# Sums of squares gathered on VectorE, rows of x requested ahead of weights, and a later l2 sum in a one-layer trunk kernel

### Which function is being tuned?

```python
h = h + token_mixers(rms_norm(h, norm1_g), ...)   # short conv and gated delta net, q and k l2-normalised
h = h + peer(rms_norm(h, norm2_g), ...)           # product-key experts, 128 x 128
y = rms_norm(h, final_norm_g)

def rms_norm(x, g):
    return x * rsqrt(mean(x * x, axis=-1) + EPS) * g
def l2_norm(x):
    return x * rsqrt(sum(x * x, axis=-1) + EPS)
```

### Which lines change?

Four things are changed. In stage E, the queue issues each row of x before the two weight pieces that it stood behind. For norms 1 and 2, VectorE adds the 16 squared tiles into rst, and TensorE sums rst once with two matmuls; norm 0 is as it was. ScalarE waits for VectorE's additions where it waited for TensorE's sums, and VectorE's and ScalarE's loops of stage E are unrolled. TensorE's l2 sum of the last q/k tile (15) stands behind product 16 instead of ahead of it.

```diff
         def x_again(i):
             for u in range(2):
-                loads(HPE + 2 * i + u, 2)
                 if not isinstance(i, int):
                     sp.wait_ge(S[f"evacuated{u}"], EV_E[u] + i)
                 sp.dma_start(xr[u][:, :], x_in[:, 2 * i + u, :]).then_inc(S[f"xr_in{u}"], 16)
+                loads(HPE + 2 * i + u, 2)
...
         def square(c, k, u):
-            if not (isinstance(k, int) and KD * c + k < 2):
-                act.wait_ge(S["norm_sum"], KD * c + k - 1)
+            if c == 0 and k >= 2:
+                act.wait_ge(S["norm_sum"], k - 1)
+            if c and k >= 2:
+                act.wait_ge(S["sq_added"], (KD - 1) * (c - 1) + max(1, k - 2))
             act.activation(sq[u][:, :], mg[:, k, :], ACT.Square).then_inc(S["norm_sq"], 1)
...
-        def e(i):
-            if not isinstance(i, int):
-                act.wait_ge(S["evacuated1"], EV_E[1] + i)
-                square(1, 2 * i - 1, 1)
-            act.wait_ge(S["evacuated0"], EV_E[0] + i + 1)
-            square(1, 2 * i, 0)
...
+        for k in range(KD):
+            act.wait_ge(S[f"evacuated{k % 2}"], EV_E[k % 2] + k // 2 + 1)
+            square(1, k, k % 2)
...
+        def add_square(c, k):
+            wait("norm_sq", KD * c + k + 1)
+            if k > 1:
+                wait("sq_added", (KD - 1) * (c - 1) + k - 1)
+            if k:
+                dve.tensor_tensor(rst[:, :], sq[0][:, :] if k == 1 else rst[:, :], sq[k % 2][:, :], ALU.add
+                                  ).then_inc(S["sq_added"], 1)
...
-        with loop(dve, 0, KD // 2) as i:
-            for u in range(2):
-                wait(f"xr_in{u}", 16 * i + 16)
-                wait("piece_used", P_E + 4 * i + 2 * u + 2)
-                dve.tensor_tensor(halves(mg[:, 2 * i + u, :]), halves(xr[u][:, :]), both(u), ALU.add
-                                  ).then_inc(S[f"evacuated{u}"], 1)
+        for m in range(KD):
+            u = m % 2
+            wait(f"xr_in{u}", 16 * (m // 2) + 16)
+            wait("piece_used", P_E + 2 * m + 2)
+            dve.tensor_tensor(halves(mg[:, m, :]), halves(xr[u][:, :]), both(u), ALU.add
+                              ).then_inc(S[f"evacuated{u}"], 1)
+            if m:
+                add_square(1, m - 1)
+        add_square(1, KD - 1)
...
-        collect(HPS + 8 * (NG - EARLY), NG - 1)
+        collect(HPS + 8 * (NG - EARLY), NG - 1, lambda d: add_square(2, 2 * d - 1) if d else None,
+                lambda d: add_square(2, 2 * d))
+        add_square(2, KD - 1)
...
+        def whole_sum(c):
+            pe.wait_ge(S["sq_added"], (KD - 1) * c)
+            for half in range(2):
+                last = pe.matmul(aux[:, half, 0:HT], const("ones"), rst[:, half * HT:(half + 1) * HT],
+                                 start=True, stop=True)
+            last.then_inc(S["norm_sum"], 1)
...
+        product(HPA + 2 * H, 0, 0, H, xh, xl, 2)
         l2_sum(2 * H - 1, 1)
-        with loop(pe, H, N_A // 2) as i:
+        product(HPA + 2 * H + 1, 0, 1, H, xh, xl, 2)
+        with loop(pe, H + 1, N_A // 2) as i:
...
         def e(i):
-            first = isinstance(i, int)
-            product(HPE + 2 * i, 0, 0, EV_E[0] + i, xh, xl, 2, merged_ready if first else None)
-            if not first:
-                norm_sum(1, 2 * i - 1, 1)
-            product(HPE + 2 * i + 1, 0, 1, EV_E[1] + i, xh, xl, 2)
-            norm_sum(1, 2 * i, 0, start=first)
+            for u in range(2):
+                product(HPE + 2 * i + u, 0, u, EV_E[u] + i, xh, xl, 2,
+                        merged_ready if isinstance(i, int) and u == 0 else None)
         peel(pe, KD // 2, e)
-        norm_sum(1, KD - 1, 1, stop=True)
+        whole_sum(1)
...
-        values(HPS + 8 * (NG - EARLY), NG - 1, 1, [e - KD // 2 for e in EV_END], last_sums)
-        last_sums(KD // 2)
+        values(HPS + 8 * (NG - EARLY), NG - 1, 1, [e - KD // 2 for e in EV_END])
+        whole_sum(2)
```

More of the change, by code:

```diff
@@ L245, in trunk_program @@
     names = """raw_full0 raw_full1 hi_done lo_done piece_used group_done evacuated0 evacuated1
-        const_in x_in0 x_in1 x_in2 x_in3 norm_sq norm_sum norm_ms norm_root norm_inv norm_step norm_scaled norm_hi norm_lo
+        const_in x_in0 x_in1 x_in2 x_in3 norm_sq sq_added norm_sum norm_ms norm_root norm_inv norm_step norm_scaled norm_hi norm_lo
         conv_step conv_done silu_done pads_set kept_sv0 kept_sv1
@@ L802, in _ @@
         merged_hi(KD - 1)
-        def e(i):
-            if not isinstance(i, int):
-                act.wait_ge(S["evacuated1"], EV_E[1] + i)
-                square(1, 2 * i - 1, 1)
-            act.wait_ge(S["evacuated0"], EV_E[0] + i + 1)
-            square(1, 2 * i, 0)
-        peel(act, KD // 2, e)
-        act.wait_ge(S["evacuated1"], EV_F[1])
-        square(1, KD - 1, 1)
+        for k in range(KD):
+            act.wait_ge(S[f"evacuated{k % 2}"], EV_E[k % 2] + k // 2 + 1)
+            square(1, k, k % 2)
         act.wait_ge(S["piece_used"], P_F)
@@ L942, in norm @@
         def norm(c):
-            wait("norm_sum", KD * (c + 1))
+            wait("norm_sum", KD + c)
             dve.tensor_scalar(halves(ms[:, :]), aux[:, 0:2, 0:HT], 1.0 / D, EPS, ALU.mult, ALU.add
@@ L1800, in hidden, with values @@
                 product(hp + k, 0, k % 2, (ev0, ev1)[k % 2] + k // 2, xh, xl, 2)
-        def values(hp, g, par, ev, after=lambda d: None):
+        def values(hp, g, par, ev):
             pe.wait_ge(S["m_lo"], G2 * g + G2)
@@ L1809, in values @@
                           ("group_done", "piece_used")[x:])
-                after(d)
         hidden(HPU, EV_U[0], EV_U[1])
```

### What does the profiler show before the change?

How to read it: one execution, slowest core, us unless ns; L and a number is a source line. 1 busy time by engine, 2 the same in 40 slices (tenths; PEclk the granted TensorE clock), 3 DMA queues, 4 the chain that set the end, 5 groups by cost and what they waited for, 6 DMA issues and landing times.

```text
span 5707.2 us, 104018 instructions
## 1 busy us (share of the span) xinstructions
PE 5526.0 (97%) x42652; PEld 5442.0 (95%) x42652; DVE 2060.1 (36%) x3017; ACT 737.9 (13%) x1559; POOL 2792.9 (49%) x1576
## 2 busy tenths in 40 slices
PE   8999999999999887999999999999999999999998
PEld 7999999999999787999999999999999999999997
DVE  6943332222520399684332222222222222222223
ACT  3410000011100100684000000000000000000000
POOL 3544334344555343434555555555555555555553
PEclk9999999999999898999999999999999999999999
DMA  3332222223342212455332222222222222222222
GB/s 105 94 93 71 76 68 81 88 91 114 117 154 97 77 63 67 136 172 177 123 110 101 91 99 90 91 101 90 98 92 93 98 90 90 102 90 99 90 94 82
DMA packets 229458, 564.52 MB, mean 99 GB/s; under 512 B 53520, under 2 KB 102928, under 8 KB 224016
## 3 DMA queue, kind: packets, MB, share of 16 engines
q1 hardware_dynamic: 229136, 559.46, 29.4%
HBM read 488.65 MB, written 70.74 MB: 98 GB/s over the span
## 4 chain that ended last, share of the span: by engine, by line
PE 86%; DVE 5%; issue 2%; ACT 0%; DMA 0%; POOL 0%; DVEq 0%; SPq 0%; ACTq 0%; POOLq 0%
PE ps L1497 79%; PE aux L1778 2%; PE aux L1614 2%; PE aux L1517 1%; PE aux L1684 1%; PE aux L1683 0%; DVE sel L1372 0%; DVE ti L1328 0%; DVE mrall L1329 0%; DVE ti L1336 0%; DVE oa L1397 0%; DVE xl L961 0%; DVE tv L1325 0%; DVE sel L1347 0%; DVE posu L1353 0%
## 5 line engine op out<-in xcount | busy, mean ns | idle before, releaser
L1497 PE MATMUL ps<-xh,wh 128*128 128x288 f32 x7968 | 2400.3, 301 | 41.1 <-DVE xl L961 37.2
L1497 PE MATMUL ps<-xl,wh 128*128 128x288 f32 x7968 | 2358.7, 296 | 0.0
L1497 PE MATMUL ps<-xh,wl 128*128 128x288 f32 x7968 | 2349.7, 295 | 4.6 <-issue 4.6
L569 POOL CAST wh<-wr 128x1024 fp32r<-128x1024 f32 x786 | 836.1, 1064 | 2809.4 <-PE ps L1497 1640.2
L571 POOL TENSOR_TENSOR wl<-wr,wh 128x1024 fp32r<-128x1024 f32 x786 | 1956.7, 2489 | 63.0
L1497 PEld LDWEIGHTS ps<-xh,wh 128*128 128x128 f32 x7968 | 1502.3, 189 | 66.8 <-issue 43.7
L1497 PEld LDWEIGHTS ps<-xh,wl 128*128 128x128 f32 x7968 | 1508.1, 189 | 0.0
L1497 PEld LDWEIGHTS ps<-xl,wh 128*128 128x128 f32 x7968 | 1505.3, 189 | 1.8
L1497 PE MATMUL ps<-yh,wh 128*128 128x288 f32 x4608 | 1368.2, 297 | 4.7 <-DVE yl L1427 4.7
L1497 PE MATMUL ps<-yl,wh 128*128 128x288 f32 x4608 | 1360.6, 295 | 0.0
L1497 PE MATMUL ps<-yh,wl 128*128 128x288 f32 x4608 | 1356.0, 294 | 0.0
(11 more groups left out here) (232 smaller groups left out, 2507.7 us busy)
## 6 DMA issues: line engine op xcount, KB each, us to landing
wr<-in_w SPq DMA_DIRECT2D x786, 512.0 KB, 3.3
gates_s<-gbuf SPq DMA_DIRECT2D x12, 3072.0 KB, 12.0
gtile<-gates_s SPq DMA_DIRECT2D x32, 1152.0 KB, 5.7
qkv<-qkv_s SPq DMA_DIRECT2D x9, 768.0 KB, 5.2
hid_s<-gl SPq DMA_DIRECT2D x20, 288.0 KB, 11.9
gl<-hid_s SPq DMA_DIRECT2D x20, 288.0 KB, 4.0
mg<-in_x SPq DMA_DIRECT2D x4, 1152.0 KB, 9.3
qkv_s<-lo SPq DMA_DIRECT2D x16, 288.0 KB, 3.0
```

The costliest lines, as they stand in the source:

```text
L569: pool.tensor_copy(wh[u][:, :, :], wr[u][:, :, :]).then_inc(S["hi_done"], 1)
L1497: mm_ = pe.matmul(ps[slot][:, half, 0:HT], a[w][:, t, :], b[:, k, cols], start=first and t == tiles_[0] and x == 0, stop=last and t == til ...
```

### What were the times without the change?

| | |
|---|---|
| time, median of 3 | 5714.03 us (5710.3 to 5715.08) |
| profiled execution: its own time, its span | 5709.0 us, 5707.2 us |
| granted TensorE clock, mean | 0.982 |
| busy: PE / PEld / POOL / DVE / ACT | 97% / 95% / 49% / 36% / 13% |
| DMA | 99 GB/s mean |
| chain that ended last | PE 86%, DVE 5%, issue 2% |
| one weight piece on GpSimd: cast, subtraction | 1064 ns, 2489 ns |
| one weight piece on the DMA queue, issue to landing | 3.3 us |

### What was expected?

TensorE, busy for 97% of the span where the change acts, was taken to set the pace. Terms 12.0 + 10.3 + 8 + 4 = 34 us took 5714 to 5680 us, range 5670 to 5689.

### Faster or slower?

The edit saved 0.57% of the run time.

| | before | after |
|---|---|---|
| time, median of 5 | 5715.08 us (5710.30 to 5717.28) | 5680.99 us (5679.08 to 5686.81) |
| profiled execution: its own time, its span | 5709.0 us, 5707.2 us | 5680.99 us, 5679.2 us |
| ratio after / before | | 0.9943, 95% interval 0.9928 to 0.9957 |

What follows compares the result with a forecast made beforehand.

Steps and rivals of the forecast that it cites:

- the one named first: Sums of squares out of TensorE's stream: 12.0 us in the output projection, 10.3 us in the last group.
- A row of squares costs 0.86 us of TensorE: Output projection and last group: two rows cost four matmuls, 1.72 us; 14 rows give 12.0 us, 12 rows 10.3 us.
- The last row of x stands behind the weights, and asking for it first gives 8 us: End of output projection: addition starts some 8 us sooner, less 0.9 us for VectorE, plus about 1 us: 8 us.
- the price of VectorE's part: End of output projection: only the last VectorE addition lengthens a chain, by about 0.9 us with its hand-over.
- a gain of 1 us: End of output projection: the sum need not run at half pace, 2.29 us against 1.13 us.
- The end of the kernel gives nothing: Very end: the last addition replaces two or three rows TensorE still had to sum there; nothing counted.
- The last l2 sum gives 4 us, as a new wait for weights takes 6 us of 10: End of q/k part: 10 us of wait and slow summing go; weights behind a store cost 6 us, leaving 4 us.
- Nothing else moves: Rest of the kernel: no term counted; TensorE time taken out comes back whole unless a wait opens elsewhere.
- The way to slower that was named: Both stages: VectorE additions and GpSimd splits stretch each other, weights 3 us late over 30 products, 5770 us; slower 0.02.

### Why the prediction came true in its sum, and where its steps were wrong

The forecast was 5680 us, and 5680.99 us was measured. The main cause is the one named first: sums of squares for two norms stood in the stream of TensorE, which sets the pace, and now do not. With this part of the change alone the kernel took 5679.25 us, 35 us less than before, as much as the whole change. Of these, 25 us are the matmuls themselves: 13.4 us in the output projection (14 products took 179.20 us in place of 192.55) and 11.6 us in the last expert group. That the whole came out within 1 us is luck: three steps were off, and gains and losses of up to 17 us in stages that the prediction held to be unmoved happened nearly to cancel. What was left of them, a loss of 6 us in the traces, was made up by scatter, as the trace of before lies 6 us under its median.

- **A row of squares costs 0.86 us of TensorE.** Too small by a tenth. A product with its row took 13.75 us, and without it 12.80 us, so a row cost 0.95 us. The 0.86 us were half of the time from the first matmul of two rows to the first of the next product. That product's first matmul then took 0.51 us instead of 0.30, and its second started 0.35 us behind it instead of 0.13: these 0.22 us for two rows were not counted. 26 rows gave 25.0 us where 22.3 us were forecast.
- **The last row of x stands behind the weights, and asking for it first gives 8 us.** The wait was read rightly: alone, this part made the kernel 9.3 us faster. But in company with the additions it gave 5.3 us in the trace. The step that failed is the price of VectorE's part: 0.9 us were forecast, and 4.05 us came. Two additions took 3.84 us, while GpSimd split a weight piece, and the one sum of TensorE still ran at half pace (2.29 us) after an idle time of 4.67 us, where a gain of 1 us had been counted. With the row of x alone the last row's sum came after an idle time of 0.71 us and took 1.24 us.
- **The end of the kernel gives nothing.** Right: from the last addition to the reading of the sum 3.8 us passed where it was 4.1 us.
- **The last l2 sum gives 4 us, as a new wait for weights takes 6 us of 10.** The mechanism was there in every line: the weights were asked for at 297.19 us, behind the store, and TensorE waited 6.45 us. The stage gained 3.4 us, and 2.4 us in a second execution. But this part, as the change writes it, made the kernel slower as a whole: with it undone the kernel took 5676.09 us, 5 and 6 us less than the two medians of the changed kernel. The step that failed is one that the prediction did not have. To place the sum one product on, the change wrote two products of TensorE's program out (192 matmuls more), and the loops behind them took longer: the nine chunks of the delta-net stage took 929.6 us in place of 912.9. With the old order in the program of the new length they took 929.9 us; with the new order in a program of the old length 919.4 us, and that kernel took 5672.95 us. So the length or the placement of the program costs 10 of the 17 us: 5.1 us are more idle time of TensorE at the first matmuls of a chunk, and 5.1 us are the price of 10.2 us more at the lower level of its clock (75.1 us of the stage against 64.9 us). The other 6.5 us are the lower level too, 64.9 us against 51.2 us before, and 0.6 us of idle time, worked out to 7.4 us. Why the lower level held longer there was not found, and it is no mark of the new order: with TensorE's program of before and only the rows of x asked for earlier it held for 58.0 us, and the chunks took 916.2 us.
- **Nothing else moves.** Wrong, in the other direction too. With no edit there, the second half of the queries and scores behind norm 1 became 5.4 us shorter (the first half 1.1 us longer) and the expert groups 6.5 us. With the sums of squares alone taken out of TensorE's stream, 2.7 and 5.5 us of this are there. In the queries it is VectorE's pace and not TensorE's program: five waits of TensorE for VectorE's search for the best scores took 47.8 us before, 42.7 us after, and 44.3 us with the sums alone. Why that search took less time was not traced. In the expert groups, the kernel before has 11 gaps of TensorE, 4.6 us in all, in which it waits for nothing that the wait rows show; each ends 1.2 to 1.5 us after a packet of instructions has landed, as in the chunks. After the change there are none, and with the sums alone 0.1 us. So shorter code or another placement likely gave these 4.6 us back; no run varied it by itself in these groups, and the other 2 us are open.

In the traces the terms of the prediction give 34 us (13.4 + 11.6 + 5.3 + 3.4 + 0.3), and the things left out, +16.6, -2.0, -4.3 and -6.5 with 2.0 us of small ones, come to a loss of some 6 us: the traces differ by 28.0 us. The other 6 us between that and the medians is the profiled execution of before, which lay as much under its median. In which stage those 6 us lie no trace shows, so the median cannot be added up from stages to better than that.

**The way to slower that was named** was additions of VectorE and splits of GpSimd that stretch each other until weights come late. They do stretch: the additions into rst took from 0.75 to 2.71 us. But TensorE never waited for it in the stream: the 14 products of the output projection took 12.80 us each. It cost time only at the end of the stage, where the additions stand in the chain. The Trainium skill, SBUF — State Buffer, § SBUF: two separate sides, has a port pair that VectorE and GpSimd hold in turn, each for a whole instruction, when VectorE's operation has two inputs in SBUF and GpSimd's reads SBUF. The trace agrees: of the last two additions of the output projection, the first took 1.03 us and ended 0.61 us after GpSimd's cast, and the second took 2.71 us and ended 0.61 us after GpSimd's subtraction of 2.73 us. The evacuation just ahead of them, with one input in PSUM, took its usual 0.75 us beside the same cast.

The gaps in the chunks stand at the first matmuls of a chunk, and the page's row of the instruction queue rose from 296 packets to 304 with the longer program. The trace tells more: over the nine chunks 56 packets moved before and 74 after, and each of the gaps of 2 us or more (one before, four after) ends 1.2 to 1.6 us after such a packet landed. The Trainium skill, Runtime: NRT & Kernel Launch, § Instruction fetch mechanics, says that a branch whose target is not in the current window makes the engine fetch the page before it goes on. The trace agrees: TensorE stood from 1040.54 to 1043.20 us, nine matmuls into a series, and a packet of 16 KB moved from 1040.89 to 1041.88 us; with the shorter program the same place has no such gap. Which engine's instructions a packet carries the traces do not say.

### What carries over to other kernels?

Work taken out of the stream of the engine that sets the pace came back whole here (25.0 us for 26 rows); price it by the pace of the loop with and without it (13.75 against 12.80 us a product), not by the gap that it fills. Where a reduction is moved to another engine, its last step stands in the chain: read what that operation costs beside whatever the neighbour does at that moment, not its cost alone (3.84 against 1.61 us for two additions). And a move that writes products out ahead of long loops is to be timed against the same order at the old program length: here the same order of work took 5681 us in one form and 5673 us in the other, 32 to 34 and 39 us under the kernel before that was timed beside each. Where a forecast meets the median, add up the stages all the same: here three terms and three stages without an edit were off.

### What did the runs show of the hardware?

- The stage of nine chunks took 929.57, 929.70 and 929.86 us in three executions of two kernels with 192 more matmuls of program ahead of it, and 912.93, 912.92, 914.76, 916.21 and 919.37 us in five kernels without them. Where a stage that was not touched changes its time, it need not be scatter.
- TensorE stood still for 2.0 to 2.8 us at the first matmuls of some chunks, four times with the longer program and once with the shorter, and went on 1.2 to 1.6 us after a packet of the instruction queue had landed.
- A gap of 2.66 us in TensorE's stream was followed by matmuls at the lower of its two clock levels (1.22 us for two where 0.70 us is usual). The mean granted clock over the nine chunks was 0.97 before and 0.96 after, which is 51.2 and 75.1 us at the lower level. So a gap can cost more than its own length: between the two forms of the same order the gaps differ by 5.1 us and the stage by 10.2 us.
- One addition of two 128x576 tiles in SBUF took 0.75 to 2.71 us on VectorE, by what GpSimd did meanwhile: 0.75 us with GpSimd idle (the last four of the kernel), 1.03 us with a cast, 2.71 us with a subtraction.
